# A feed-forward block's second phase: other PSUM banks for the third pass, later norm scaling, another engine for the split of the turned rows

### What is the reference?

```python
def _layer_norm(x, g, b):
    mu = jnp.mean(x, axis=-1, keepdims=True)
    var = jnp.mean(jnp.square(x - mu), axis=-1, keepdims=True)
    return (x - mu) * lax.rsqrt(var + LN_EPS) * g + b

def _swiglu(x, w_in, w_out):          # w_in (1024, 5632), w_out (2816, 1024)
    a, u = jnp.split(x @ w_in, 2, axis=-1)
    return (jax.nn.silu(a) * u) @ w_out

h = _layer_norm(ALPHA * h + 0.5 * _swiglu(h, ffn1_w_in[i], ffn1_w_out[i]), ln1_g[i], ln1_b[i])
z = h @ w_mix_in                      # its first columns are the "filling" units below
# then: attention, HGRN2, projections, norm, second SwiGLU, norm, per-layer embedding
```

### Which lines change?

The third pass writes banks 0, 2, 4 and 5 instead of 4 to 7, so its first tile waits for the first pass's additions alone; the filling units take banks 6 and 7 instead of 0 and 2, and wait for the second pass's additions. `add_out` comes one unit earlier in VectorE's order. Of the first norm half, `scales` comes three units later in VectorE's order (behind unit 35, not 32), ScalarE's rows one unit later, the turning two. Of the second half, the scaling of the turned rows goes from VectorE to ScalarE, and the low parts go from GpSimd to VectorE.

```diff
-LN_BANKS = (1, 3) * (KT // 2) + (1, 3, 4, 5, 6, 7, 1, 3)
+LN_BANKS = (1, 3) * (KT // 2) + (1, 3, 0, 2, 4, 5, 1, 3)
...
-    def gain_vector(self, dve, n):
-        self.wait_gained(dve, n)
-        y, turned, gain, bias = self.gained(n)
-        dve.tensor_scalar(y, turned, gain, bias, ALU.mult, ALU.add).then_inc(self.y_ready, 1)
...
         self.row_gpsimd(pool, TT - 1)
-        for n in range(KT, LN_PARTS):
-            self.low(pool, n)
...
-FILL_BANKS = (0, 2)
+FILL_BANKS = (6, 7)
...
         if n in (10, 12, 14, 16):
-            order += [("high", part - 1), ("high", part)]
+            order += [("spread", part - 1), ("spread", part)]
...
         def out_bank(q, t, c):
-            return 2 * t + c if q == 0 else 4 + 2 * (t % 2) + c
+            if q == 0:
+                return 2 * t + c
+            return 4 + 2 * (t % 2) + c if q == 1 else ((0, 2), (4, 5))[t % 2][c]
...
-                if NORM_AT < n <= NORM_AT + 4:
-                    L.row_scalar(act, n - NORM_AT - 1)
+                if NORM_AT + 1 < n <= NORM_AT + 5:
+                    L.row_scalar(act, n - NORM_AT - 2)
...
-                elif what == "high":
+                elif what == "spread":
+                    L.gain_scalar(act, n)
                     L.high(act, n)
...
-                if n % FT == 2 and n > FT:
+                if n % FT == 1 and n > FT:
                     add_out(n // FT - 1)
...
                 if n == STATS_AT[3]:
                     L.moments(dve, 0)
+                if n == NORM_AT + 1:
                     L.scales(dve, 0)
...
-                elif what == "turn":
-                    L.gain_vector(dve, n)
+                elif what == "spread":
+                    L.low(dve, n)
...
                         elif f == 0:
-                            pe.wait_ge(out_free, (0, 0, 8)[q] + 2 * x + c + 1)
+                            pe.wait_ge(out_free, 2 * x + c + 1 if q == 1 else (8, 8 + c + 1)[x])
...
                     if n < 8:
-                        pe.wait_ge(out_free, 8)
+                        pe.wait_ge(out_free, 12)
...
-NORM_AT, TURN_AT = 34, 38
+NORM_AT, TURN_AT = 34, 40
```

### What did one profiled run look like?

The page is one execution under the profiler, slowest core; times in us unless marked ns, Lnnn a source line. Parts: engine busy times, 40 slices in busy tenths (PEclk is TensorE's granted clock), DMA queues, the critical chain, the costliest instruction groups (busy, mean ns, idle before and its releaser), DMA issues. The chain is left out here.

```text
span 1413.6 us, 17421 instructions; the slowest of 8 cores (1403.9 to 1413.6 us)
## 1 busy us (share of the span) xinstructions
PE 1348.8 (95%) x6618; PEld 1115.0 (79%) x6618; DVE 753.6 (53%) x959; ACT 580.0 (41%) x865; POOL 456.8 (32%) x313
## 2 busy tenths in 40 slices
PE   6899999999999999988988999999999999977996
PEld 5688888888888888877866998988788888855885
DVE  6854445444444544656584324325443542388996
ACT  4433333333333333465573323225432121366874
POOL 4575665555663600001037323231132000043014
PEclk8899999999999999999999999999999999999999
DMA  5232222223326755766884213204311111397993
GB/s 180 66 99 89 90 90 78 70 77 90 90 90 176 209 144 142 198 184 185 251 253 148 76 45 120 75 31 149 111 45 45 60 55 57 137 322 256 338 325 121
DMA packets 62802, 189.75 MB, mean 134 GB/s; under 512 B 8064, under 2 KB 14080, under 8 KB 62208
## 3 DMA queue, kind: packets, MB, share of 16 engines
q1 hardware_dynamic: 62576, 184.45, 41.9%
q10 hardware_dynamic: 144, 4.19, 1.0%
HBM read 176.56 MB, written 12.06 MB: 133 GB/s over the span
## 5 line engine op out<-in xcount | busy, mean ns | idle before, releaser
L117 DVE TENSOR_TENSOR w_lo<-w_raw,w_hi 128x1024 fp32r<-128x1024 f32 x154 | 196.2, 1281 | 196.0 <-ACT w_hi L112 97.6
L1144 PE MATMUL bank<-hT_hi,w_hi 128*128 128x512 f32 (+2 forms) x576 | 212.5, 369 | 2.7 <-PEq L347 2.0
L1144 PE MATMUL bank<-hT_lo,w_hi 128*128 128x512 f32 (+2 forms) x576 | 210.2, 365 | 0.0
L1144 PE MATMUL bank<-hT_hi,w_lo 128*128 128x512 f32 (+2 forms) x576 | 209.4, 364 | 0.0
L134 PE MATMUL bank<-w_hi,hT_hi 128*128 128x512 f32 x352 | 139.6, 397 | 8.6 <-DVE hT_lo L827 4.7
L135 PE MATMUL bank<-w_lo,hT_hi 128*128 128x512 f32 x352 | 138.5, 394 | 0.0
L136 PE MATMUL bank<-w_hi,hT_lo 128*128 128x512 f32 x352 | 138.4, 393 | 0.0
L112 ACT ACTIVATE w_hi<-w_raw 128x1024 fp32r<-128x1024 f32 x87 | 91.5, 1056 | 87.5 <-DMA w_raw<-in_units 75.7
L1144 PEld LDWEIGHTS bank<-hT_hi,w_hi 128*128 128x128 f32 x576 | 109.3, 190 | 22.9 <-issue 7.9
L1144 PEld LDWEIGHTS bank<-hT_hi,w_lo 128*128 128x128 f32 x576 | 109.2, 190 | 15.0
L1144 PEld LDWEIGHTS bank<-hT_lo,w_hi 128*128 128x128 f32 x576 | 109.3, 190 | 13.9
(11 more groups left out here) (321 smaller groups left out, 2931.0 us busy)
## 6 DMA issues: line engine op xcount, KB each, us to landing
w_raw<-in_units SPq DMA_DIRECT2D x222, 512.0 KB, 5.1
acc<-in_units SPq DMA_DIRECT2D x44, 512.0 KB, 11.8
more_raw<-in_units SPq DMA_DIRECT2D x24, 512.0 KB, 11.1
g_rows<-ffn_tiles SPq DMA_DIRECT2D x44, 256.0 KB, 4.5
ffn_lo_raw<-g_rows SPq DMA_DIRECT2D x22, 256.0 KB, 4.4
ffn_lo_raw<-g_rows SPq DMA_DIRECT2D x44, 128.0 KB, 4.2
acc<-in_x ACTq DMA_DIRECT2D x1, 4096.0 KB, 16.9
rows<-in_ln_rows SPq DMA_DIRECT2D x3, 1024.0 KB, 19.4
```

What stands on the lines that cost most here:

```text
L117: dve.tensor_tensor(self.lo[:, ring_slot(u), :], self.raw[:, u % RAW_SLOTS, :], self.hi[:, ring_slot(u), :].bitcast(F32), ALU.subtract).th ...
L1144: ins = pe.matmul(out, (s_hi, s_hi, s_lo)[x % 3], (m_hi, m_lo, m_hi)[x % 3], start=p.opens and x == 0, stop=p.closes and x == n - 1)
```

### How long did it take before?

| what | value |
|---|---|
| time, median of 3 | 1414.93 us (1413.48 to 1580.14) |
| the profiled execution's own time | 1415.38 us |
| its span on the slowest core (all cores 1403.9 to 1413.6) | 1413.6 us |
| busy PE / DVE / ACT / POOL over the span | 1348.8 / 753.6 / 580.0 / 456.8 us |
| 660 to 700 us (third pass): PE busy, granted clock, moved | 40.00 of 40.00 us, 1.00, 236 GB/s |
| 708 to 745 us (filling): PE / DVE / ACT / POOL busy | 31.75 / 31.47 / 26.87 / 13.73 us |
| PE waits of 642 to 752 us: for `acc` L842 | 3.9 us, once |
| the same: for `w_lo` L117 at the filling units | 6.0 us, 8 times |
| the same: for the block's end (PEq L347) | 2.0 us, once |
| VectorE's wait for ScalarE's deviation (L194) | 5.9 us, once |

### What happened to the run time?

Faster: a run takes 0.68% less time than it did.

The changed kernel takes 1404.82 us (median; 1403.74 to 1404.82 in the undisturbed executions) against 1414.45 us: ratio 0.9932, 95% interval 0.9912 to 0.9951, or 9.6 us less. Some executions run at a lower granted clock on one die; ratios leave them out, and since the later sessions had many of them, the mean span of single cores whose granted clock stayed above 0.98 is given beside the ratios.

A forecast was written before the change was run, and what follows sets the result against it. The prediction took TensorE to set the time where the change acts; 5.4 + 2 = 7.4 us saved, with 0 for the norm, takes 1414.9 to 1407.5 us, range 1403.5 to 1412.

The forecast's parts named there:

- The banks: Second to third pass: TensorE's 3.88 us wait for VectorE's addition and 1.6 us at half clock go; 5.4 us back.
- The norm: First norm half's later scaling: removes a 5.9 us wait of VectorE that no TensorE wait follows; sized 0.
- The filling: Filling's end: GpSimd's last pair closes the block after TensorE's last matmul; moving its work saves about 2 us.
- The pacing: Turned rows while filling: ScalarE needs 4.9 us per pair, nearly GpSimd's old 4.8 us, so the pairs gain little.

### Why the total was nearly right and two of its terms were not

**The main cause of the 9.6 us** is that two waits of TensorE ahead of the filling are gone, and with them the matmuls at half clock that followed 13 of these 16 waits (two on each of eight cores). Moving only the norm's scales behind three more units (and ScalarE's rows one unit later) let the cores end 4.5 us earlier; changing only the banks and the addition's place, 5.2 us; both, with the turning two units later and the filling left as it was, 9.9 us. The stretch from VectorE's first statistics (about 580 us) to the filling shrank by 9.6 us in the whole change, from 125.4 to 115.8 (mean of eight cores). 6.3 us of that are the two waits themselves (means 3.41 and 2.88 us); nearly all of the remaining 3.3 us is the half clock: counted over all matmuls of the stretch that start more than 0.3 us apart without such a wait, the time above 0.23 us each fell from 3.95 to 0.74 us a core, by 3.2 us.

**The banks, sized 5.4 us: right.** The forecast was that the third pass would open on banks long empty, and that the whole wait for VectorE's addition with its half-clock tail would come back. Alone it gave 4.9 us in the stretch and 5.2 us at the cores' end. The size had been read on the slowest core, which had the longest such wait (3.88 us, the mean is 2.88); it came out half a microsecond above what the stretch gave.

**The norm, sized 0: wrong.** The forecast said that VectorE's 5.9 us wait for the deviation was followed by no wait of TensorE. It was, in the kernel before: the reciprocal stood in VectorE's order behind the split of unit 32, the deviation in ScalarE's order behind the rounding of unit 34, and that came late (2.37 us without its weights, then 1.28 us for a table load). The split of unit 33 stood behind the reciprocal, TensorE used up the units that were ready, and 3.2 us after VectorE's wait began (599.6 to 602.8 us) it stood still for 4.72 us, released by `hT_lo` and not by anything named like the norm. Then it issued at half clock until 612.7 us. The list of TensorE's waits given with the profile of before covers 642 to 752 us only, so this wait is not in it; and the trace names the instruction that came last, not what had delayed it. In the changed kernel, putting one line back alone, so that the reciprocal stands behind unit 32 again, cost 5.3 us of the stretch and brought the wait back on every core.

**The filling, sized 2 us: wrong.** The forecast was that GpSimd's last pair held the block open about 2 us after TensorE's last matmul, and that this tail would go with GpSimd's work. The pacing was forecast rightly: two scalings with their rounding, two weight roundings and part of a copy keep ScalarE busy for 4.6 to 5.0 us a pair, and GpSimd's pairs had come every 4.8 us. But the tail, TensorE's wait for the end of the block, did not go with GpSimd, it changed hands. Timelines of the kernel after, core 6, at the block's end (ScalarE, VectorE, TensorE):

```profile
732.59 1.04 ACT L112 ACTIVATE w_hi<-w_raw 128x1024 fp32r<-128x1024 f32 x1
734.96 0.77 ACT L244 ACTIVATE ffn_y<-bank,ffn_cols 128x512 f32<-128x512 f32 x1
737.63 1.04 ACT L112 ACTIVATE w_hi<-w_raw 128x1024 fp32r<-128x1024 f32 x1
...
737.76 0.69 DVE L252 TENSOR_TENSOR hT_lo<-ffn_y,hT_hi 128x512 fp32r<-128x512 f32 x1 [0.64 <-ACT hT_hi L248]
738.71 1.23 DVE L117 TENSOR_TENSOR w_lo<-w_raw,w_hi 128x1024 fp32r<-128x1024 f32 x1 [0.26 <-ACT w_hi L112]
...
737.63 0.40 PE L1141 MATMUL bank<-w_hi,hT_lo 128*128 128x512 f32 x1
740.74 0.77 PE L1141 MATMUL bank<-hT_hi,w_hi 128*128 128x512 f32 x1 [2.71 <-PEq L340]
```

TensorE's last filling matmul is issued at 737.63; ScalarE's last rounding and copy and VectorE's last split come after it, and the split, which ends at 739.94, is the last work that the trace shows before the next block starts at about 740.7. Where the 0.8 us between them go is not shown (before, the next block started 0.3 us behind GpSimd's last subtraction). TensorE's wait at the block's end grew from 2.0 to 2.7 us. From the turning to the next stage the whole change saves 0.5 us; with the engines of the turned rows changed alone, the cores ended no earlier (+0.5 us, standard error 0.4), and with all but these changed, the gain was whole (9.9 us).

**That the range held is in part luck:** a term put at 0 that was worth about 5 us, and a term of 2 us that was worth nothing, partly cancelled, 7.4 us forecast against 9.6 measured; the measured time lies 1.3 us above the range's lower end (1403.5).

**What stays open:** the filling's first part was 1.1 us longer after, but 0.4 to 0.7 us longer in every variant, and between the cores of before and after it ranges from 17.7 to 21.6 us, with ScalarE waiting for weights to land; no run isolates it. When only the norm's scales and rows moved, the wait at the third pass's start grew by half a microsecond; why is not shown. Nor was the earlier addition separated from the other banks, or the turning's two units from the rest.

### What carries over to other kernels?

When an in-order engine waits for a small result of another, compare where the two instructions stand in their orders (here behind unit 32 and behind unit 34), look at what stands behind the waiting one, and follow TensorE for as long as its supply of ready units lasts: the stall appears later and under another name. Move such an instruction to where its input is surely there; three units did it here. And when work leaves the engine that closes a block, work out who closes it next before counting the tail as gained.

### What did the runs show of the hardware that was not expected?

- A wait can cost more than its length. After 4.72 us without matmuls the next dozen were issued 0.43 us apart instead of 0.23 (607.50 to 612.73 us), another 2.5 us. 0.43 us for 512 columns is the lower of the two clock levels, 1.2 GHz. The Trainium skill ("TensorE: Matmul & The Clock Gate", section "Wait — 56ns, not 53.3ns?") gives 426.7 ns between such matmuls at that level; the trace agrees. Length alone does not tell which waits are followed by it: in the kernel before, it came behind waits of 2.40 and 2.42 us (cores 5 and 0) and not behind one of 2.66 (core 3); in the changed kernel with the scales put back, one of 3.40 us was followed by full clock (core 5).
- GpSimd was slow at a two-input subtraction for two reasons. The low part of one turned row block (128x512) took 2.27 us there in the filling and 0.69 us on VectorE, 3.3 times as long. But at 629.90 us, where it did not meet VectorE at its start, the same subtraction took GpSimd 1.30 us, 1.9 times as long. The Trainium skill ("GPSIMD Engine Reference", section "4.1 Engine selection") has about 2 times; the trace agrees for the subtraction that VectorE does not hold up. The rest of the 2.27 us is the next point. Neither mattered for the time.
- GpSimd and VectorE hold each other up. While GpSimd did those subtractions, VectorE's weight splits took 1.42 us on average (up to 1.73); with GpSimd idle, 1.22 us. The two rows (groups of instructions by line, of the filling's second part: the kernel before, and the one with the turned rows alone):

```profile
L117 DVE TENSOR_TENSOR w_lo<-w_raw,w_hi 128x1024 fp32r<-128x1024 f32 x10 | 14.1, 1420 | 3.4 <-ACT w_hi L112 3.4
```

```profile
L117 DVE TENSOR_TENSOR w_lo<-w_raw,w_hi 128x1024 fp32r<-128x1024 f32 x11 | 13.3, 1224 | 4.0 <-ACT w_hi L112 4.0
```

Single rows of the kernel before, core 6 (timelines of VectorE and GpSimd), show how:

```profile
629.90 1.30 POOL L257 TENSOR_TENSOR hT_lo<-ffn_y,hT_hi 128x512 fp32r<-128x512 f32 x1 [20.52 <-ACT hT_hi L253]
...
642.81 0.69 DVE L257 TENSOR_TENSOR hT_lo<-ffn_y,hT_hi 128x512 fp32r<-128x512 f32 x1
643.01 1.63 POOL L257 TENSOR_TENSOR hT_lo<-ffn_y,hT_hi 128x512 fp32r<-128x512 f32 x1 [5.44 <-ACT hT_hi L253]
643.91 1.81 DVE L117 TENSOR_TENSOR w_lo<-w_raw,w_hi 128x1024 fp32r<-128x1024 f32 x1 [0.42 <-ACT w_hi L112]
...
737.49 1.21 DVE L117 TENSOR_TENSOR w_lo<-w_raw,w_hi 128x1024 fp32r<-128x1024 f32 x1
737.59 4.49 POOL L257 TENSOR_TENSOR hT_lo<-ffn_y,hT_hi 128x512 fp32r<-128x512 f32 x2 [0.31 <-ACT hT_hi L253]
```

In each overlap the one that starts first keeps its time and the later one is lengthened. GpSimd's subtraction at 643.01 starts inside VectorE's of 642.81 to 643.50 and takes 1.63 us instead of 1.30; the split at 643.91 starts inside GpSimd's and ends 1.1 us behind it, after 1.81 us instead of 1.23. The split at 737.49, 0.1 us ahead of GpSimd, takes its 1.21 us. These rows fit two engines that take turns at such instructions; no run isolates it.
